# TensorE's order in a mixer step: the output projection in five longer pieces around the links of the block inverse

## The chip, the cores and the metric

The kernel runs on one core of one Trainium2 chip. The metric is the device time of one execution in microseconds (us), lower is better. Each time below is of a whole execution of the program, or of a stretch of its one profiled execution where that is said.

## What is computed

One layer of a hybrid encoder over `x` of 1024 tokens x 1024 features, float32:

```
h    = rms_norm(x, g_pre_mix);  proj = h @ w_in
A    = gated delta rule, 4 heads of 128, in chunks (conv + SiLU, L2-normed q, k)
         a_mat = eye + strict_lower(kbeta k^T * decay)
         u, w  = triangular_solve(a_mat, rhs)
         v_new = u - w state; o = q_dec state + qk v_new; state = state * g_last + k_dec^T v_new
B    = sliding-window attention, 8 heads of 64, 2 kv heads, learned sinks
x    = x + rms_norm(concat(A, B) @ w_out, g_post_mix)
h    = rms_norm(x, g_pre_ffn);  u = causal_conv3(h @ w_up) + b
out  = x + rms_norm((gelu(gate) * val) @ w_down, g_post_ffn)
```

The solve is done through an inverse of the unit lower triangular `a_mat`. The output projection is `concat(A, B) @ w_out`.

## The kernel before

The program has three blocks, one after another: the input projection, the mixer (`mix_block`) and the feed-forward part. The change touches the mixer alone.

The mixer works on 8 tiles of 128 tokens (T = 8), in steps t = 0 to 7, each a call of `step` on every engine. Steps 0, 1, 6 and 7 are written out, steps 2 to 5 are a hardware loop of two rounds of two steps. Step t holds four kinds of work:

- **b** functions: the recurrence of tile t (state, v_new, o), with PE lines L1457 (`b_ks`), L1463, L1469, L1476, L1482;
- **a** and **c** functions: for tile t + 1, all that does not need the state (the block inverse) and the attention;
- **d** functions with argument t - 1: the output projection of that tile (`d_mm`), of which the arguments are a half of the 1024 columns and the list of k blocks of 128 of the contraction. One k block is three matmuls of 128x512 in fp32r, L1542, L1543, L1544. The step with t = 0 has none of it;
- **d_tr2**, **d_norm** and the like for tile t - 2, and `a_norms` of tile t + 2: sums of squares as 8 matmuls with one column each (L1388; 16 in the trace, as the hardware splits each float32 matmul in two).

The inverse is built by doubling: six links n = 1 to 6, and each link is a chain across engines:

- PE `a_off(n)` (L1429): `low_t x inv` into PSUM bank a0; then VectorE (DVE) `a_off` (L1143) masks it into `off`;
- PE `a_inv(n)` (L1441, and L1443 for the sixth): `inv_t x off` into bank a2; then DVE `a_inv` (L1148) adds it to the inverse; the next `a_off` waits for it;
- PE `a_trinv(n)` (L1450) transposes the new inverse into bank a1, and ScalarE (ACT) copies it to `inv_t` (L954), for which `a_inv(n + 1)` waits.

Each engine has an order written out by hand in its `step`, and runs strictly in it. A piece of `d_mm` that stands between two links fills time in which PE would wait for DVE. Other fillers between links are attention's `c_trp` (L1514), `c_pv` (L1522), `c_scores` (L1507), and `d_tr2` (L1556). On DVE, `b_mix` (L1182, four SCALAR_TENSOR_TENSOR instructions) stands between `a_off(1)` and `a_inv(1)`; on GpSimd (POOL) `d_res` (L882) follows `a_init_t`. Waits go by counting semaphores:

```
after(pe, free["a0"], u, 2 + n)      # a_inv(n): DVE has made off
after(pe, free["a2"], u, n)          # a_off(n), n > 1: DVE has added link n - 1
after(pe, free["a2"], t)             # start of a step: the sixth link is in
```

Of the kernel before, what the change touches and what calls it, by code (L numbers as in the profile page):

```python
# [520 lines left out]
def after(eng, tally, t, k=None):  # L521

    value = tally.at(t, tally.per if k is None else k)
    if not isinstance(value, int) or value > tally.credit:
        eng.wait_ge(tally.sem, value)
# [17 lines left out]
def mix_block(nc, io, kept):  # L543
# [11 lines left out]
    with ExitStack() as ctx:  # L555
# [812 lines left out]
        def _(pe):  # L1368
# [14 lines left out]
            def a_norms(u):  # L1383
                after(pe, squared, u)
                after(pe, qkv_in, u)
                fill("a1", u, 1)
                for c in range(2 * H):
                    op = pe.matmul(ps["a1"][:, c:c + 1], squares[:, c], ones[:, 0:1], start=True, stop=True)  # L1388
                op.then_inc(full["a1"].sem, 1)
# [63 lines left out]
            def b_ks(t):  # L1453
                after(pe, st_set, t - 1)
                after(pe, e_free, t - 3)
                for h in range(H):
                    op = pe.matmul(bank("b0")[:, h], k_t[:, h], state[:, h], start=True, stop=True)  # L1457
                op.then_inc(full["b0"].sem, 1)

            def b_vnew(t):  # L1460
                after(pe, free["b0"], t, 1)
                for h in range(H):
                    op = pe.matmul(bank("b0")[:, h], inv_t[:, h], resid[:, h], start=True, stop=True)  # L1463
                op.then_inc(full["b0"].sem, 1)

            def b_o1(t):
                after(pe, o_set, t - 1)
                for h in range(H):
                    op = pe.matmul(bank("b1")[:, h], q_t[:, h], state[:, h], start=True, stop=True)  # L1469
                op.then_inc(full["b1"].sem, 1)  # L1470

            def b_ds(t):
                after(pe, free["b0"], t, 2)
                after(pe, kout_set, t)
                for h in range(H):
                    op = pe.matmul(bank("b0")[:, h], k_out[:, h], v_new[:, h], start=True, stop=True)  # L1476
                op.then_inc(full["b0"].sem, 1)

            def b_o2(t):
                after(pe, o1_set, t)  # L1480
                for h in range(H):
                    op = pe.matmul(bank("b1")[:, h], qk_t[:, h], v_new[:, h], start=True, stop=True)  # L1482
                op.then_inc(full["b1"].sem, 1)
# [64 lines left out]
            def d_tr2(v, t):  # L1548
                after(pe, st_set, t)
                after(pe, o_set, t)  # L1550
                after(pe, dh, v)
                after(pe, e_free, v - 1)
                for b in range(2):
                    for j in range(4):
                        k = 4 * b + j
                        op = pe.transpose(bank(f"b{b}")[:, j], y[:, k * P:(k + 1) * P], ident)  # L1556
                    op.then_inc(e_full.sem, 1)
# [42 lines left out]
            def step(t, par, n, a, d, e):  # L1600
                A = (lambda f, *w: f(t + 1, *w)) if a else (lambda f, *w: None)
                D_ = (lambda f, *w: f(t - 1, *w)) if d else (lambda f, *w: None)
                after(pe, free["a2"], t)
                b_ks(t)
                A(a_tr)
                b_vnew(t)
                A(a_sums)
                D_(d_tr, 1 - par)
                A(c_trq)
                b_o1(t)  # L1610
                A(a_trk)
                b_ds(t)
                A(c_trk)
                b_o2(t)
                A(a_kk)
                A(c_scores, 1 - par, 0)
                A(a_kq)
                D_(d_mm, 0, [0, 1, 2, 3])
                A(a_trl)
                D_(d_mm, 0, [4, 5, 6])  # L1620
                A(a_off, 1)
                D_(d_mm, 0, [7])
                A(a_inv, 1)
                D_(d_mm, 1, [0])
                A(a_off, 2)
                A(a_trinv, 1)
                A(c_trp, 0)
                A(a_inv, 2)
                D_(d_mm, 1, [1])
                A(a_off, 3)  # L1630
                A(a_trinv, 2)
                A(c_pv, 1 - par, 0)
                A(a_inv, 3)
                A(a_off, 4)
                A(a_trinv, 3)
                D_(d_mm, 1, [2])
                A(c_scores, 1 - par, 1)
                A(a_inv, 4)
                D_(d_mm, 1, [3])
                A(a_off, 5)  # L1640
                A(a_trinv, 4)
                if e:
                    d_tr2(t - 2, t)
                A(a_inv, 5)
                A(c_trp, 1)
                D_(d_mm, 1, [4])
                A(a_off, 6)
                A(a_trinv, 5)
                D_(d_mm, 1, [5, 6])
                if n:  # L1650
                    a_norms(t + 2)
                A(a_inv, 6)
                D_(d_mm, 1, [7])
                A(c_pv, 1 - par, 1)

            steps(pe, step)
            d_tr(T - 1, 1)
            d_mm(T - 1, 0, list(range(KD)))
# [466 lines left out]
```

## Time and profile before

| what | us |
|---|---|
| median of 3 runs (1460.33 to 1465.41) | 1465.1 |
| time of the profiled execution | 1462.3 |
| its span (first to last instruction) | 1460.5 |
| mixer steps 1 to 6, from L1457 to L1457, 382.36 to 670.12 | 287.76 |
| step 5 of them, from L1457 at 575.93 to L1457 at 624.34 | 48.41 |
| TensorE busy in the span | 1355.5 (93%) |
| mean granted TensorE clock, share of full speed | 0.965 |

The span is cut by engine and line. A row of the order-of-time view gives the start, the duration of the merged group, the engine, the line and the operation, and in brackets how long the engine sat idle just before it and which instruction ended that. A float32 matmul stands twice in the trace, so four heads give x8.

### The profile page before, as it was taken

The page shows a single profiled execution, that of the slowest core. Times are in us where ns is not written, and L with a number is a line of the kernel's source. Part 1 is how long each engine was busy: PE and PEld are TensorE (multiplying, and loading weights), DVE is VectorE, ACT ScalarE, POOL GpSimd, SP SyncE. Part 2 cuts the span into 40 slices and gives each one's busy share as a digit, 9 for nine tenths or more (in the row PEclk, how much of TensorE's full clock was granted, in tenths as well). Part 3 has the DMA queues.
Part 4 walks back from the last instruction along what each step waited for, and adds up shares of the span by engine and source line. Part 5 has one row for each costly group of instructions (what it writes and reads, how often), then busy time and mean ns, then how long its engine had stood idle before and what let it go on. Part 6 is the DMA issues. An engine that isn't in the chain of part 4 may idle for free.

```text
span 1460.5 us, 18291 instructions
## 1 busy us (share of the span) xinstructions
PE 1355.5 (93%) x6919; PEld 1145.0 (78%) x6919; DVE 720.7 (49%) x989; ACT 407.7 (28%) x672; POOL 198.9 (14%) x202
## 2 busy tenths in 40 slices
PE   5899999587999999998799999999999999999995
PEld 4788888476888788877588888888888888888884
DVE  5233444335645555564545626355454526445458
ACT  4221232324324333433433122212212121211212
POOL 1121000024313432341210000000000000000005
PEclk9999999778999999999799999999999999999998
DMA  7220331442102111201422111010111111010023
GB/s 238 91 97 40 103 88 57 124 166 66 37 23 73 37 58 50 72 15 44 134 73 80 36 57 57 29 57 29 57 57 57 34 52 57 29 57 29 29 97 134
DMA packets 63707, 99.39 MB, mean 68 GB/s; under 512 B 4111, under 2 KB 48815, under 8 KB 63663
## 3 DMA queue, kind: packets, MB, share of 16 engines
q1 hardware_dynamic: 63663, 98.80, 20.0%
q8 instruction: 28, 0.46, 0.1%
q14 instruction: 16, 0.13, 0.0%
HBM read 78.83 MB, written 19.96 MB: 68 GB/s over the span
## 4 chain that ended last, share of the span: by engine, by line
PE 48%; POOL 1%; DVE 1%; issue 1%; ACT 0%; POOLq 0%
PE f_ps_up L2038 11%; PE f_ps_up L2039 11%; PE f_ps_up L2040 11%; PE sums L2057 5%; PE sums L2058 5%; PE sums L2056 5%; POOL stage L1765 1%; POOL f_conv L1765 0%; DVE split L1963 0%; POOL f_stat L2022 0%; DVE f_w_lo L1904 0%; ACT f_w_hi L1836 0%; POOLq L1672 0%; DVE f_conv L1976 0%; DVE h_t L1956 0%
## 5 line engine op out<-in xcount | busy, mean ns | idle before, releaser
L2038 PE MATMUL f_ps_up<-split,f_w_hi 128*128 128x512 f32 x704 | 275.7, 392 | 2.2 <-DVE split L1963 2.2
L2039 PE MATMUL f_ps_up<-split,f_w_hi 128*128 128x512 f32 x704 | 275.3, 391 | 0.0
L2040 PE MATMUL f_ps_up<-split,f_w_lo 128*128 128x512 f32 x704 | 275.2, 391 | 0.0
L1909 DVE SCALAR_TENSOR_TENSOR f_conv<-f_ps_up,f_taps,f_conv 128x1023 f32<-128x1023 f32 x88 | 112.8, 1282 | 275.2 <-ACT f_conv L1840 269.7
L2038 PEld LDWEIGHTS f_ps_up<-split,f_w_hi 128*128 128x128 f32 x704 | 133.0, 189 | 30.8 <-DVE split L1963 2.0
L2040 PEld LDWEIGHTS f_ps_up<-split,f_w_lo 128*128 128x128 f32 x704 | 133.0, 189 | 27.8
L2039 PEld LDWEIGHTS f_ps_up<-split,f_w_hi 128*128 128x128 f32 x704 | 133.0, 189 | 27.5
L1840 ACT ACTIVATE f_conv<-f_ps_up,f_taps 128x1024 f32<-128x1024 f32 x44 | 53.2, 1209 | 325.9 <-PE f_ps_up L2040 325.9
L1921 DVE TENSOR_TENSOR h_t<-sums,h_t 128x512 f32<-128x512 f32 x176 | 116.3, 687 | 37.3 <-PE sums L2058 37.1
L2056 PE MATMUL sums<-f_w_hi,f_y_hi 128*128 128x512 f32 x320 | 124.5, 389 | 0.0
L2057 PE MATMUL sums<-f_w_lo,f_y_hi 128*128 128x512 f32 x320 | 124.5, 389 | 0.0
L2058 PE MATMUL sums<-f_w_hi,f_y_lo 128*128 128x512 f32 x320 | 124.5, 389 | 0.0
L2022 POOL TENSOR_TENSOR f_stat<-f_stat,f_power 128x1 f32<-128x1 f32 x8 | 5.4, 671 | 695.4 <-DVE f_stat L2006 695.4
L1904 DVE TENSOR_TENSOR f_w_lo<-stage,f_w_hi 128x2048 fp32r<-128x2048 f32 x33 | 75.6, 2290 | 49.0 <-ACT f_w_hi L1836 49.0
L474 PE MATMUL ps_g<-wbuf,tile_hi 128*128 128x512 f32 (+1 forms) x192 | 69.9, 364 | 6.4 <-DVE wbuf L409 6.4
L1429 PE MATMUL m_ps_a<-m_inv,m_low_t 128*128 128x128 f32 x384 | 57.5, 296 | 19.3 <-DVE m_inv L1148 17.0
L494 PE MATMUL ps_g<-h_hi,wbuf 128*128 128x512 f32 x192 | 74.8, 390 | 0.0
L496 PE MATMUL ps_g<-h_hi,wbuf 128*128 128x512 f32 x192 | 74.7, 389 | 0.0
L495 PE MATMUL ps_g<-h_lo,wbuf 128*128 128x512 f32 x192 | 74.7, 389 | 0.0
L1429 PEld LDWEIGHTS m_ps_a<-m_inv,m_low_t 128*128 128x128 f32 x384 | 50.7, 202 | 29.3 <-DVE m_inv L1148 25.4
L2056 PEld LDWEIGHTS sums<-f_w_hi,f_y_hi 128*128 128x128 f32 x320 | 60.1, 188 | 12.5
L2058 PEld LDWEIGHTS sums<-f_w_hi,f_y_lo 128*128 128x128 f32 x320 | 60.1, 188 | 12.5
(242 smaller groups left out, 2250.8 us busy)
## 6 DMA issues: line engine op xcount, KB each, us to landing
stage<-in_w_up SPq DMA_DIRECT2D x22, 1024.0 KB, 5.1
stage<-in_w_down SPq DMA_DIRECT2D x11, 1024.0 KB, 4.9
raw<-in_w_in SPq DMA_DIRECT2D x6, 1024.0 KB, 6.3
stage<-qkv SPq DMA_DIRECT2D x8, 768.0 KB, 4.2
qkv<-xin SPq DMA_DIRECT2D x11, 512.0 KB, 3.2
rows<-row SPq DMA_DIRECT2D x8, 644.0 KB, 3.2
stage<-rows SPq DMA_DIRECT2D x8, 644.0 KB, 4.7
xin<-in_x SPq DMA_DIRECT2D x8, 512.0 KB, 4.7
```

The source lines that it names most:

```text
L494: pe.matmul(bank, w_hi, h_hi[:, k, cols], start=(k == 0), stop=False)
L495: pe.matmul(bank, w_hi, h_lo[:, k, cols], start=False, stop=False)
L1429: op = pe.matmul(bank("a0")[:, h], low_t[:, h], inv[:, h], start=True, stop=True)
L1904: dve.tensor_tensor(w_lo[:, kind], raw[:, slot], w_hi[:, kind].bitcast(F32), ALU.subtract).then_inc(s_wlo, 1)
L1909: op = dve.scalar_tensor_tensor(conv[:, q, k:S], ps_up[:, q % 2, 0:S - k], taps[:, bass.ds(ct + (FTAPS - 1 - k) * 2 * FT, 1)], conv[:, q, ...
L1921: dve.tensor_tensor(cols, ps_dn[:, (2 * t + half) % 4], cols, ALU.add).then_inc(s_acc, 1)
L2038: pe.matmul(bank, hi, h_hi[:, k, cols], start=(k == 0), stop=False)
L2039: pe.matmul(bank, hi, h_lo[:, k, cols], start=False, stop=False)
L2040: op = pe.matmul(bank, lo, h_hi[:, k, cols], start=False, stop=(k == KD - 1))
L2056: pe.matmul(bank, y_of(0, last)[:, k, y], dn_w(0, kind)[:, k, cols], start=(k == 0), stop=False)
L2057: pe.matmul(bank, y_of(0, last)[:, k, y], dn_w(1, kind)[:, k, cols], start=False, stop=False)
L2058: op = pe.matmul(bank, y_of(1, last)[:, k, y], dn_w(0, kind)[:, k, cols], start=False, stop=(k == 1))
```

## The change

TensorE's order of the output projection's matmuls in a step is changed, and nothing else: no other engine's code, and no instruction's work. The calls of `d_mm` stood at ten places and stand at five:

| place in a step | k blocks before | k blocks after |
|---|---|---|
| between `a_kq` and `a_trl` | half 0: 0 to 3 | the same |
| ahead of `a_off(1)` | half 0: 4, 5, 6 | half 0: 4, 5, 6, 7 |
| ahead of `a_inv(1)` | half 0: 7 | none |
| ahead of `a_off(2)` | half 1: 0 | none |
| ahead of `a_off(3)` | half 1: 1 | half 1: 0, 1 |
| ahead of `a_inv(4)` | half 1: 2, ahead of `c_scores` | half 1: 2, 3, 4, behind `c_scores` |
| ahead of `a_off(5)` | half 1: 3 | none |
| ahead of `a_off(6)` | half 1: 4 | half 1: 5, 6, 7 |
| ahead of `a_norms` | half 1: 5, 6 | none |
| ahead of `c_pv(1)` | half 1: 7 | none |

```
--- before.py
+++ after.py
@@ -1617,40 +1617,35 @@
                 A(a_kq)
                 D_(d_mm, 0, [0, 1, 2, 3])
                 A(a_trl)
-                D_(d_mm, 0, [4, 5, 6])
+                D_(d_mm, 0, [4, 5, 6, 7])
                 A(a_off, 1)
-                D_(d_mm, 0, [7])
                 A(a_inv, 1)
-                D_(d_mm, 1, [0])
                 A(a_off, 2)
                 A(a_trinv, 1)
                 A(c_trp, 0)
                 A(a_inv, 2)
-                D_(d_mm, 1, [1])
+                D_(d_mm, 1, [0, 1])
                 A(a_off, 3)
                 A(a_trinv, 2)
                 A(c_pv, 1 - par, 0)
                 A(a_inv, 3)
                 A(a_off, 4)
                 A(a_trinv, 3)
-                D_(d_mm, 1, [2])
                 A(c_scores, 1 - par, 1)
+                D_(d_mm, 1, [2, 3, 4])
                 A(a_inv, 4)
-                D_(d_mm, 1, [3])
                 A(a_off, 5)
                 A(a_trinv, 4)
                 if e:
                     d_tr2(t - 2, t)
                 A(a_inv, 5)
                 A(c_trp, 1)
-                D_(d_mm, 1, [4])
+                D_(d_mm, 1, [5, 6, 7])
                 A(a_off, 6)
                 A(a_trinv, 5)
-                D_(d_mm, 1, [5, 6])
                 if n:
                     a_norms(t + 2)
                 A(a_inv, 6)
-                D_(d_mm, 1, [7])
                 A(c_pv, 1 - par, 1)
 
             steps(pe, step)
```

TensorE's order in the first step of the hardware loop, around the first link: L1429 is `a_off`, L1441 is `a_inv`, L1542 to L1544 are one k block. Before, from `a_off(1)` to `a_off(2)`:

```order
L1429 MATMUL m_ps_a<-m_inv,m_low_t 128x128 x4
L1542 MATMUL sums<-split,m_mix_hi 128x512
L1543 MATMUL sums<-split,m_mix_hi 128x512
L1544 MATMUL sums<-split,m_mix_lo 128x512
L1441 MATMUL m_ps_a<-m_off,m_inv_t 128x64 x4
L1542 MATMUL sums<-split,m_mix_hi 128x512
L1543 MATMUL sums<-split,m_mix_hi 128x512
L1544 MATMUL sums<-split,m_mix_lo 128x512
L1429 MATMUL m_ps_a<-m_inv,m_low_t 128x128 x4
```

And after, from the last k block ahead of `a_off(1)` to `a_off(2)`:

```order
L1542 MATMUL sums<-split,m_mix_hi 128x512
L1543 MATMUL sums<-split,m_mix_hi 128x512
L1544 MATMUL sums<-split,m_mix_lo 128x512
L1429 MATMUL m_ps_a<-m_inv,m_low_t 128x128 x4
L1441 MATMUL m_ps_a<-m_off,m_inv_t 128x64 x4
L1429 MATMUL m_ps_a<-m_inv,m_low_t 128x128 x4
```

`a_off(1)`, `a_inv(1)` and `a_off(2)` now follow each other with nothing between, and the k block that stood behind `a_off(1)` stands ahead of it.

The same engine in the same step, behind `a_off(6)`: L1450 is `a_trinv(5)`, L1388 `a_norms`, L1443 `a_inv(6)`, L1522 `c_pv(1)`. Before, from k block 5 on:

```order
L1542 MATMUL sums<-split,m_mix_hi 128x512
L1543 MATMUL sums<-split,m_mix_hi 128x512
L1544 MATMUL sums<-split,m_mix_lo 128x512
L1542 MATMUL sums<-split,m_mix_hi 128x512
L1543 MATMUL sums<-split,m_mix_hi 128x512
L1544 MATMUL sums<-split,m_mix_lo 128x512
L1388 MATMUL m_ps_a<-m_table,m_squares 128x1 x8
L1443 MATMUL m_ps_a<-m_inv_t,m_off 128x64 x4
L1542 MATMUL sums<-split,m_mix_hi 128x512
L1543 MATMUL sums<-split,m_mix_hi 128x512
L1544 MATMUL sums<-split,m_mix_lo 128x512
L1522 MATMUL m_ps_c<-m_v_b,m_p_t 128x64 x4
```

And after, from the last matmul of k block 7 on, with `a_off(6)` (L1429) behind it:

```order
L1544 MATMUL sums<-split,m_mix_lo 128x512
L1429 MATMUL m_ps_a<-m_inv,m_low_t 128x128 x4
L1450 MATMUL m_ps_a<-m_table,m_inv 128x128 x4
L1388 MATMUL m_ps_a<-m_table,m_squares 128x1 x8
L1443 MATMUL m_ps_a<-m_inv_t,m_off 128x64 x4
L1522 MATMUL m_ps_c<-m_v_b,m_p_t 128x64 x4
```

Behind `a_off(6)` no k block is left in the step: blocks 5, 6 and 7 all stand ahead of it.

## Rows read from the trace of the kernel before

**Rows 1.** The page: span, and TensorE's busy time, share and instructions.

```profile
span 1460.5 us, 18291 instructions
...
PE 1355.5 (93%) x6919; PEld 1145.0 (78%) x6919; DVE 720.7 (49%) x989; ACT 407.7 (28%) x672; POOL 198.9 (14%) x202
```

**Rows 2.** PE, step 5, first links: start, us, engine, line, operation [idle before].

```profile
591.73 0.48 PE L1542 MATMUL sums<-split,m_mix_hi 128*128 128x512 f32 x1
...
593.88 1.05 PE L1429 MATMUL m_ps_a<-m_inv,m_low_t 128*128 128x128 f32 x8
...
595.86 1.10 PE L1441 MATMUL m_ps_a<-m_off,m_inv_t 128*128 128x64 f32 x8 [0.22 <-DVE m_off L1143]
...
599.27 1.16 PE L1429 MATMUL m_ps_a<-m_inv,m_low_t 128*128 128x128 f32 x8 [1.57 <-DVE m_inv L1148]
```

**Rows 3.** PE in order of time, step 5, links three to six.

```profile
603.26 1.08 PE L1429 MATMUL m_ps_a<-m_inv,m_low_t 128*128 128x128 f32 x8
...
605.50 1.08 PE L1441 MATMUL m_ps_a<-m_off,m_inv_t 128*128 128x64 f32 x8
607.10 1.16 PE L1429 MATMUL m_ps_a<-m_inv,m_low_t 128*128 128x128 f32 x8 [0.52 <-DVE m_inv L1148]
...
610.10 1.00 PE L1441 MATMUL m_ps_a<-m_off,m_inv_t 128*128 128x64 f32 x8
...
611.81 1.16 PE L1429 MATMUL m_ps_a<-m_inv,m_low_t 128*128 128x128 f32 x8
...
616.18 1.05 PE L1429 MATMUL m_ps_a<-m_inv,m_low_t 128*128 128x128 f32 x8
...
620.62 1.08 PE L1443 MATMUL m_ps_a<-m_inv_t,m_off 128*128 128x64 f32 x8
```

**Rows 4.** `b_mix` and `d_res` of step 5, and `b_mix` of step 1.

```profile
595.58 3.30 DVE L1182 SCALAR_TENSOR_TENSOR m_mix_a<-stage,m_o_stat 128x128 f32<-128x128 f32 x4
...
595.57 2.38 POOL L882 TENSOR_TENSOR x_tile<-x_tile,m_y 128x1024 f32<-128x1024 f32 x1
...
402.35 1.13 DVE L1182 SCALAR_TENSOR_TENSOR m_mix_a<-stage,m_o_stat 128x128 f32<-128x128 f32 x4
```

**Rows 5.** PE, end of step 0, which has no pieces.

```profile
376.40 1.16 PE L1429 MATMUL m_ps_a<-m_inv,m_low_t 128*128 128x128 f32 x8
...
378.76 1.92 PE L1388 MATMUL m_ps_a<-m_table,m_squares 128*128 128x1 f32 x16 [0.77 <-ACT m_inv_t L954]
380.54 1.08 PE L1443 MATMUL m_ps_a<-m_inv_t,m_off 128*128 128x64 f32 x8
...
382.36 1.60 PE L1457 MATMUL sums<-m_state,m_k_t 128*128 128x128 f32 x8
```

**Rows 6.** PE, end of step 4, up to L1457.

```profile
573.41 1.08 PE L1443 MATMUL m_ps_a<-m_inv_t,m_off 128*128 128x64 f32 x8
...
575.93 1.11 PE L1457 MATMUL sums<-m_state,m_k_t 128*128 128x128 f32 x8
```

**Rows 7.** PE in order of time, step 7: `d_tr2`.

```profile
689.11 1.06 PE L1556 MATMUL sums<-m_table,m_y 128*128 128x128 f32 x8 [1.08 <-DVE m_y L1233]
```

**Rows 8.** Stretches L1443 to L1394, ends of steps: us, PE busy, PEclk.

```profile
425.42:432.84 7.42, 7.12 (x45) 0.77 0.00 0
474.23:482.92 8.69, 8.64 (x46) 0.61 0.01 2
524.48:531.95 7.47, 7.12 (x46) 0.77 0.00 1
573.41:579.25 5.84, 5.49 (x45) 1.00 0.00 0
620.62:628.06 7.44, 7.09 (x45) 0.77 0.00 0
```

**Rows 9.** PE, first link of step 0, which has no pieces.

```profile
352.18 2.08 PE L1429 MATMUL m_ps_a<-m_inv,m_low_t 128*128 128x128 f32 x8 [1.34 <-DVE m_inv L1137]
355.20 1.94 PE L1441 MATMUL m_ps_a<-m_off,m_inv_t 128*128 128x64 f32 x8 [0.95 <-DVE m_off L1143]
```

More of the change, by code:

```diff
@@ L1619, in step @@
                 A(a_trl)
-                D_(d_mm, 0, [4, 5, 6])
+                D_(d_mm, 0, [4, 5, 6, 7])
                 A(a_off, 1)
-                D_(d_mm, 0, [7])
                 A(a_inv, 1)
-                D_(d_mm, 1, [0])
                 A(a_off, 2)
@@ L1628, in step @@
                 A(a_inv, 2)
-                D_(d_mm, 1, [1])
+                D_(d_mm, 1, [0, 1])
                 A(a_off, 3)
@@ L1635, in step @@
                 A(a_trinv, 3)
-                D_(d_mm, 1, [2])
                 A(c_scores, 1 - par, 1)
+                D_(d_mm, 1, [2, 3, 4])
                 A(a_inv, 4)
-                D_(d_mm, 1, [3])
                 A(a_off, 5)
@@ L1645, in step @@
                 A(c_trp, 1)
-                D_(d_mm, 1, [4])
+                D_(d_mm, 1, [5, 6, 7])
                 A(a_off, 6)
                 A(a_trinv, 5)
-                D_(d_mm, 1, [5, 6])
                 if n:
@@ L1652, in step @@
                 A(a_inv, 6)
-                D_(d_mm, 1, [7])
                 A(c_pv, 1 - par, 1)
```

## The prediction

> **What bounds it.** The page comes first: TensorE (PE) is busy for 93% of the span [rows 1], so time can only be won or lost where PE waits or where its clock is low. Busy time doesn't tell what a reordering does, because the same matmuls run before and after. So the second view is PE in order of time, in one late step of the mixer, and there the reader should look at two things: the distance from the start of one link's group to the start of the next, and the idle time in brackets. Step 5 is such a step [rows 2, 3].
>
> Between `a_off(1)` and `a_off(2)` PE already waits: 0.22 us ahead of `a_inv(1)` and 1.57 us ahead of `a_off(2)` [rows 2]. Ahead of `a_off(3)`, `a_off(5)`, `a_off(6)` and `a_inv(4)` it doesn't wait; the one k block that stands in each of those gaps just fills it [rows 3]. A gap with no block shows what a link needs by itself: from `a_inv(3)` to `a_off(4)` it is 607.10 - 605.50 = 1.60 us, 0.52 of it idle [rows 3]. So a block in such a gap costs about 0.1 us, and a second one in the same gap costs its whole length. That length is read in rows 2: three blocks from 591.73 to 593.88 take 2.15 us, of which 0.08 is paid once by a piece, and 0.69 by each block.
>
> **The change, link by link**, against step 5. Each distance is from start to start.
>
> - `a_off(1)` stands behind a fourth block and starts 0.69 later. `a_inv(1)` waits for DVE's answer to it, so it is 0.69 later too, and the gap ahead of it is no longer filled. Whether `a_off(2)` is later is decided on DVE, where `b_mix` stands ahead of the addition for link 1. In step 5 `b_mix` takes 3.30 us, in step 1, where POOL has no `d_res`, 1.13 [rows 4]. The 2.17 more are about the 2.38 us of `d_res`, which starts in the same moment (595.57 and 595.58). I read that as VectorE standing still until POOL is through. If so, a `b_mix` that is issued 0.69 later ends when it ends now, and `a_off(2)` doesn't move: cost 0 in steps 2 to 6. In step 1 nothing covers it: +0.7, once.
> - `a_off(3)` had no idle time ahead of it [rows 3] and gets block 0 as a second one: +0.69.
> - `a_inv(4)` had none either, 3.00 us behind `a_off(4)`; it gets blocks 3 and 4 besides 2: 2 x 0.69 = +1.38.
> - `a_off(5)` loses its block: from 1.71 us to 1.60 [rows 3]: -0.11.
> - `a_off(6)` has one block and gets three: +1.38. That DVE's answer to `a_inv(5)` is long there then doesn't help: the gap was full.
> - From `a_off(6)` to `a_inv(6)` step 5 takes 620.62 - 616.18 = 4.44 us [rows 3] with two blocks. Step 0 has the new form, with none: 380.54 - 376.40 = 4.14, and in it `a_norms` waits 0.77 for ScalarE's copy out of bank a1 [rows 5]. A group that starts behind idle time is 0.1 longer (1.16 against 1.05), which the new place doesn't have: 4.04, so -0.40. Taking away 1.46 us of blocks wins only that, since the copy becomes the wait.
> - From `a_inv(6)` to the next step's L1457: 2.52 us with a block [rows 6], 1.82 without [rows 5]: -0.70.
>
> Sum for a step: 0.69 + 1.38 - 0.11 + 1.38 - 0.40 - 0.70 = +2.24 us. Step 6 has no `a_norms`, but the same copy then holds `a_inv(6)`; I take it as equal. Steps 1 to 6: 6 x 2.24 = 13.4, and 0.7 of step 1's first link. Step 7 has no links. There `d_tr2` waits 1.08 us for DVE [rows 7], and the change puts one block (0.69) of four ahead of it instead of behind, so its chain ends 0.7 earlier. Other engines' queues are not touched; DVE, ACT and POOL wait for PE in all these gaps, and the loads on SP's queue follow PE. **At a full clock: 13.4 + 0.7 - 0.7 = +13.4 us.**
>
> **The clock.** The stretches from L1443 to L1394 hold the same instructions at the end of each step. One took 5.84 us at a granted clock of 1.00, three about 7.45 at 0.77, one 8.69 at 0.61 [rows 8]: the clock fell from its upper level, 2.4 GHz, to the lower, 1.2 GHz, after the one-column matmuls of `a_norms`, and a fall costs 1.6 us, once 2.85. Four of the five ends have one already. The first link of step 0, which has no blocks either, ran its two groups in 2.08 and 1.94 us [rows 9] against 1.05 and 1.10 in step 5 [rows 2]: the lower level as well, after idle times of 1.34 and 0.95. The change makes steps 1 to 6 like that: after `a_off(1)` about 1.1 us idle, `a_inv(1)`, and about 1.8 idle. The dense blocks just ahead speak against a fall, the long thin stretch for one. Its bounds are no new fall (0) and one in each of six steps (9.6). I take four, since also the one end without a fall loses the blocks that stood around `a_norms`: 4 x 1.6 = +6.4.
>
> **Sum.** 1462.3 (the profiled execution, 2.8 below the median of the runs shown, 1465.1) + 13.4 + 6.4 = **1482 us**, slower by 1.35%.
>
> Two rules are weighed here. The Trainium skill's page "SBUF — State Buffer", section "SBUF: two separate sides", says that a GpSimd instruction and a VectorE instruction with two SBUF inputs exclude each other for a whole instruction rather than share. The trace agrees (2.17 us added beside 2.38), but an equal split would also give a longer `b_mix`; by the rule the first link costs nothing in five steps, by a split it costs 5 x 0.69 = 3.5 us. The page "TensorE: Matmul & The Clock Gate", section "Loop structure matters more than you think", advises back-to-back matmuls so that the array stays warm. Read on the pieces alone it speaks for this change, whose pieces are longer, and gives the first rival.
>
> **Rivals.**
>
> 1. *The clock is won back, not slower.* Three blocks in a row ahead of `a_off(6)` keep the clock up over `a_norms`, and the falls at four ends go: -(1.58 + 2.85 + 1.63 + 1.60) = -7.7 [rows 8], with no new ones. Then +13.4 - 7.7 = +5.7, 1468 us, within what is no change here. It decides from a gain of 6.1 us on. For it: the stretch without a fall came in a step like the others. Against it: all blocks now lie further from `a_norms`, and step 0, without blocks, is at the lower level in L1457 (1.60 against 1.11) [rows 5, 6]. Chance 0.07.
> 2. *`b_mix` isn't covered.* VectorE and POOL share, and `a_off(2)` comes 0.69 later in five steps: +3.5, 1486 us. The lengths in rows 4 speak against it. Chance 0.1.
> 3. *The clock falls in every step's first links*: +9.6 instead of +6.4, 1485 us; some falls of double length would lie on top. For it: rows 9. Chance 0.2.
> 4. *No new fall at all*, and the old ones stay: 1462.3 + 13.4 = 1476 us. For it: in both gaps a DVE wait absorbs part of a slow group. Chance 0.18.
>
> My forecast keeps 0.45.
>
> **Numbers.** A measurement of this kernel tells about 0.5% (7.3 us) from no change. Range: low end 1472, between cases 1 and 4, for pieces that cost a little less than read; high end 1489, cases 2 and 3 together (1462.3 + 13.4 + 9.6 + 3.5 = 1488.8). Slower by over 0.5% are all cases but the first and a small part of the fourth: 0.90; same 0.08; faster 0.02, for which nothing in the profile speaks.
>
> **What would show it.** In the new trace of step 5: `a_off(1)` to `a_off(2)` about 0.7 shorter with idle of about 1.1 and 1.8 in it, and `b_mix` about 2.6 long instead of 3.3; `a_inv(2)` to `a_off(3)` up 0.69; `a_off(4)` to `a_inv(4)` about 4.4; `a_inv(5)` to `a_off(6)` about 3.4; a wait ahead of `a_norms` for ACT (L954) of about 0.8; groups of L1429 near 2 us behind the first link where the clock falls. Step 5 from L1457 to L1457 should last about 50.7 us at full clock beside 48.41 now, more with a new fall. The forecast is wrong if those distances don't grow, if the stretches of rows 8 all come out near 5.8, or if another engine turns out to hold a link, such as DVE behind `c_max`, now that `c_scores` comes ahead of the blocks.

## The result, and the profile after

| what | before | changed |
|---|---|---|
| median of the runs | 1465.26 us (4 runs, 1460.33 to 1468.40) | 1489.76 us (4 runs, 1482.83 to 1493.68) |
| span of the profiled execution | 1460.5 us [rows 1] | 1490.3 us |
| ratio | | 1.0179, 95% interval 1.015 to 1.0208 |

The change makes the kernel slower by 24.5 us. The forecast was 1482 us with a range of 1472 to 1489. The direction was right; the size was too small, and the median lies just above the range. The profiled executions, which the rest of this section reads, lie a little further apart: 1462.3 and 1492.1 us.

The page of the changed kernel: span, TensorE's busy time, and the granted clock in 40 slices.

```profile
span 1490.3 us, 18291 instructions
...
PE 1376.3 (92%) x6919; PEld 1166.6 (78%) x6919; DVE 718.2 (48%) x989; ACT 406.6 (27%) x672; POOL 199.1 (13%) x202
...
PEclk9999999787999898898989999999999999999998
```

The span is 29.8 us longer and PE is *busier* by 20.8 us (1376.3 against 1355.5 [rows 1]), with the same 6919 matmuls. No work was added, so the matmuls themselves ran slower. That is the first sign that the clock took more than was forecast. In the clock's row, slices 14 to 19 (484 to 708 us) read 8, 9, 8, 8, 9, 8.

Steps 1 to 6, L1457 to L1457. The columns are us, PE busy and count, mean granted clock, DMA share and GB/s.

```profile
384.40:433.89 49.49, 44.97 (x311) 0.96 0.13 44
433.89:484.35 50.46, 45.26 (x317) 0.97 0.15 53
484.35:538.97 54.62, 49.89 (x318) 0.87 0.15 49
538.97:593.74 54.77, 49.91 (x318) 0.87 0.13 48
593.74:648.28 54.54, 49.83 (x317) 0.88 0.14 48
648.28:700.87 52.59, 47.90 (x302) 0.87 0.06 21
```

The six together take 316.47 us, against 287.76 before: +28.71. The rest of the kernel gives +2.04 up to step 1, -0.75 in step 7 and its tail, and -0.21 after it. The +2.04 is taken as no effect of the change: the code there is the same, and in the executions profiled below step 1 begins anywhere from 381.75 to 385.65 us. Steps 3 to 6 are the long ones, at a mean clock of 0.87 or 0.88. Step 2, at 0.97, takes 50.46.

PE in order of time in step 5, the groups of the links and `a_norms`; the step starts at 593.74.

```profile
613.64 1.05 PE L1429 MATMUL m_ps_a<-m_inv,m_low_t 128*128 128x128 f32 x8
615.55 1.10 PE L1441 MATMUL m_ps_a<-m_off,m_inv_t 128*128 128x64 f32 x8 [0.86 <-DVE m_off L1143]
618.30 2.08 PE L1429 MATMUL m_ps_a<-m_inv,m_low_t 128*128 128x128 f32 x8 [1.65 <-DVE m_inv L1148]
620.17 1.06 PE L1450 MATMUL m_ps_a<-m_table,m_inv 128*128 128x128 f32 x4
...
621.96 1.94 PE L1441 MATMUL m_ps_a<-m_off,m_inv_t 128*128 128x64 f32 x8
...
626.36 1.59 PE L1429 MATMUL m_ps_a<-m_inv,m_low_t 128*128 128x128 f32 x8
...
629.10 1.08 PE L1441 MATMUL m_ps_a<-m_off,m_inv_t 128*128 128x64 f32 x8
630.70 1.16 PE L1429 MATMUL m_ps_a<-m_inv,m_low_t 128*128 128x128 f32 x8 [0.52 <-DVE m_inv L1148]
...
635.09 1.00 PE L1441 MATMUL m_ps_a<-m_off,m_inv_t 128*128 128x64 f32 x8
636.61 1.16 PE L1429 MATMUL m_ps_a<-m_inv,m_low_t 128*128 128x128 f32 x8 [0.52 <-DVE m_inv L1148]
...
638.92 1.08 PE L1441 MATMUL m_ps_a<-m_off,m_inv_t 128*128 128x64 f32 x8
...
642.34 1.05 PE L1429 MATMUL m_ps_a<-m_inv,m_low_t 128*128 128x128 f32 x8
...
644.51 1.95 PE L1388 MATMUL m_ps_a<-m_table,m_squares 128*128 128x1 f32 x16 [0.68 <-ACT m_inv_t L954]
646.31 1.08 PE L1443 MATMUL m_ps_a<-m_inv_t,m_off 128*128 128x64 f32 x8
```

Read this beside [rows 2, 3]. Each distance from start to start:

| stretch | forecast | before | changed |
|---|---|---|---|
| `a_off(1)` to `a_off(2)` | 4.70 | 5.39 | 4.66, with 0.86 and 1.65 idle |
| `a_off(2)` to `a_off(3)` | 4.68 | 3.99 | **8.06** |
| `a_off(3)` to `a_inv(3)` | 2.24 | 2.24 | 2.74 |
| `a_off(4)` to `a_inv(4)` | 4.38 | 3.00 | 4.39 |
| `a_inv(4)` to `a_off(5)` | 1.60 | 1.71 | 1.52 |
| `a_off(5)` to `a_off(6)` | 5.75 | 4.37 | 5.73 |
| `a_off(6)` to `a_inv(6)` | 4.04 | 4.44 | 3.97, with 0.68 idle for ACT |

All but two rows come out within 0.1 us of the link-by-link working. The two others lie where the groups of L1429 and L1441 take 2.08 and 1.94 us instead of 1.05 and 1.08: the lower level of the clock. It lasts about 10 us there. The cost is taken against the two stretches at full clock, 4.68 and 2.21 us (the second as e1 below has it): 8.06 - 4.68 + 2.74 - 2.21 = 3.9 us.

`b_mix` on DVE and `d_res` on POOL in the same step.

```profile
615.33 2.58 DVE L1182 SCALAR_TENSOR_TENSOR m_mix_a<-stage,m_o_stat 128x128 f32<-128x128 f32 x4
...
614.63 2.35 POOL L882 TENSOR_TENSOR x_tile<-x_tile,m_y 128x1024 f32<-128x1024 f32 x1
```

`b_mix` is issued later and is shorter (2.58 against 3.30 [rows 4]); it ends 0.93 after `d_res`, as it did before, so `a_off(2)` isn't moved in the step. And `d_tr2` in step 7:

```profile
719.85 1.06 PE L1556 MATMUL sums<-m_table,m_y 128*128 128x128 f32 x8 [0.38 <-DVE m_y L1233]
```

Its wait is 0.38 instead of 1.08 [rows 7]: the block that was put ahead of it fills 0.7.

### The profile page after: what moved, and what is told of

It reads as the page before. It is cut to its first block, busy times and chain, and to the rows that moved or that the text cites. A ratio compares the mean times of both kernels' runs of the same rounds, so it can differ in the third digit from the quotient of the medians.

```text
span 1490.3 us, 18291 instructions
## 1 busy us (share of the span) xinstructions
PE 1376.3 (92%) x6919; PEld 1166.6 (78%) x6919; DVE 718.2 (48%) x989; ACT 406.6 (27%) x672; POOL 199.1 (13%) x202
## 4 chain that ended last, share of the span: by engine, by line
PE 47%; POOL 1%; DVE 1%; issue 1%; ACT 0%; POOLq 0%
PE f_ps_up L2033 11%; PE f_ps_up L2034 11%; PE f_ps_up L2035 11%; PE sums L2052 5%; PE sums L2053 5%; PE sums L2051 5%; POOL stage L1760 1%; POOL f_conv L1760 0%; DVE split L1958 0%; POOL f_stat L2017 0%; DVE f_w_lo L1899 0%; ACT f_w_hi L1831 0%; POOLq L1667 0%; DVE f_conv L1971 0%; DVE h_t L1951 0%
## 5 line engine op out<-in xcount | busy, mean ns | idle before, releaser
L1429 PE MATMUL m_ps_a<-m_inv,m_low_t 128*128 128x128 f32 x384 | 62.0, 312 | 23.7 <-DVE m_inv L1148 21.0
L1429 PEld LDWEIGHTS m_ps_a<-m_inv,m_low_t 128*128 128x128 f32 x384 | 56.0, 219 | 30.3 <-DVE m_inv L1148 25.3
L1143 DVE TENSOR_TENSOR m_off<-m_ps_a,m_table 128x512 f32<-128x512 f32 x48 | 33.2, 691 | 91.1 <-PE m_ps_a L1429 90.7
```

Of the source, the lines that this page charges most:

```text
L1429: op = pe.matmul(bank("a0")[:, h], low_t[:, h], inv[:, h], start=True, stop=True)
```

## The experiments

After the comparison two theories stood. **A**: the clock falls between the first links because PE idles there with nothing to fill the gaps. **B**: the falls come from lumping the later blocks. A *fall* below is a stretch in which the granted clock is at the lower of its two levels; the short ones last 3 to 4 us, some about 7, the long ones about 10. A *dummy block* is three matmuls of 128x512 whose result nobody reads. "By work" is what the distances of the links at full clock give, over about 1461 us; what the measured ratio has beyond it is put down to the clock, since the work is counted. The kernel before has falls of its own, so its excess is the zero of this scale. Each ratio is against runs of the kernel before on the same chip, and the runs below were made on four chips.

| run | first gaps | later blocks | by work | measured ratio (95%) |
|---|---|---|---|---|
| e1_first_links | empty | as before | 1.003 | 1.0019 (0.9997 to 1.0041) |
| e2_all_but_first_links | as before | as changed | 1.005 | 1.0083 (1.0054 to 1.0112) |
| e3_end_alone | as before | end moved | 1.004 | 1.0039 (1.0012 to 1.0065) |
| e4_dummy | dummy blocks | as changed | 1.008 | 1.0101 (1.0069 to 1.0134) |
| f1_changed_again | empty | as changed | 1.008 | 1.0170 (1.0142 to 1.0198) |
| f2_one_back | block 7 back | as changed | 1.008 | 1.0210 (1.0183 to 1.0237) |
| f3_links_and_end | empty | end moved | 1.007 | 1.0147 (1.0121 to 1.0174) |
| f4_spread | three blocks | one each | 0.993 | **0.9911** (0.9886 to 0.9936) |
| g1_pad_one | empty | as changed, +1 dummy | 1.011 | 1.0148 (1.0125 to 1.0171) |
| g2_pad_two | empty | as changed, +2 | 1.014 | 1.0179 (1.0158 to 1.0200) |
| g3_block_at_end | empty | as changed, 7 back | 1.008 | 1.0148 (1.0119 to 1.0176) |
| g4_links_and_middle | empty | middle lumped | 1.006 | 1.0146 (1.0122 to 1.0169) |
| h1_first_pad1 | empty | as before, +1 | 1.006 | 1.0117 (1.0087 to 1.0147) |
| h2_first_pad2 | empty | as before, +2 | 1.009 | 1.0124 (1.0102 to 1.0146) |
| h3_first_pad3 | empty | as before, +3 | 1.012 | 1.0175 (1.0149 to 1.0202) |
| h4_before_pad2 | as before | as before, +2 | 1.006 | 1.0109 (1.0075 to 1.0142) |

All edits are to TensorE's order in `step`.

### e1: only the first two gaps emptied

```
-                D_(d_mm, 0, [4, 5, 6])
+                D_(d_mm, 0, [4, 5, 6, 7])
                 A(a_off, 1)
-                D_(d_mm, 0, [7])
                 A(a_inv, 1)
-                D_(d_mm, 1, [0])
                 A(a_off, 2)
...
-                D_(d_mm, 1, [1])
+                D_(d_mm, 1, [0, 1])
                 A(a_off, 3)
```

> The kernel before, with only the first two links emptied: k block 7 of half 0 stands ahead of a_off(1), block 0 of half 1 ahead of a_off(3). Theory A (the clock falls between the first links because TensorE idles there with no block to fill the gap, and one such fall costs about 3.9 us and lasts about 9 us): full-clock terms +0.69 in each of 6 steps and 0.6 in step 1, +4.8 us; with falls in about four of six steps +15.6, so about 1485 us, and a_off(2) to a_inv(2) of 3.65 us where the clock is low. Theory B (the falls come from lumping the later blocks, 2 to 4 and 5 to 7, which leaves long thin stretches elsewhere): no falls here, +4.8 us, 1470 us.

Measured: 1464.69 us (10 runs), ratio 1.0019. Steps 2 to 5 in its profile, columns as above:

```profile
428.75:476.60 47.85, 43.76 (x319) 1.00 0.16 56
476.60:524.39 47.79, 43.74 (x318) 1.00 0.17 56
524.39:572.30 47.91, 43.77 (x319) 1.00 0.16 55
572.30:620.14 47.84, 43.80 (x319) 1.00 0.16 55
```

Each takes 47.8 to 47.9 us at a clock of 1.00. Theory A as it was put failed here: the gaps are empty, with idle times as in the changed kernel, and in steps 2 to 6 there isn't one fall. The profiled execution is the fastest of the ten (1458.38 us, clock 0.972 over the whole span); the other nine have 0.967 to 0.970 and will hold some falls, at places that no profile shows. As a whole the ten are like the kernel before (0.962 to 0.972).

### e2: everything but the first gaps

```
                 D_(d_mm, 0, [4, 5, 6])
                 A(a_off, 1)
                 D_(d_mm, 0, [7])
                 A(a_inv, 1)
                 D_(d_mm, 1, [0])
                 A(a_off, 2)
...                                  the rest as in the changed kernel
```

> The changed kernel with the first two gaps filled as before (block 7 ahead of a_inv(1), block 0 ahead of a_off(2), block 1 ahead of a_off(3)). Theory A: no fall between the first links; full-clock terms 13.4 - 4.8 = +8.6 us, and if the falls at the ends of steps are gone as in the changed kernel's trace (about -6), +2.6: 1467 to 1474 us. Theory B: the falls stay, 1480 us or more, with a_off(2) to a_inv(2) at 3.65 us in several steps.

Measured: 1474.45 us, 1.0083, just past the upper end of theory A's figure. In the profile a fall behind `a_off(1)` comes once in steps 1 to 6, and is short. Theory B failed too, then: lumping the later blocks doesn't bring the long falls while the gaps are filled.

### e3: the end alone

```
-                D_(d_mm, 1, [4])
+                D_(d_mm, 1, [4, 5, 6, 7])
                 A(a_off, 6)
                 A(a_trinv, 5)
-                D_(d_mm, 1, [5, 6])
                 if n:
                     a_norms(t + 2)
                 A(a_inv, 6)
-                D_(d_mm, 1, [7])
```

> The kernel before, with blocks 5, 6, 7 of half 1 moved ahead of a_off(6), behind block 4, and none behind a_off(6). Full-clock terms for a step: a_off(6) +2.07, a_inv(6) -0.40, end -0.65: +1.0, six steps +6. If moving them makes the falls at the ends of steps vanish (theory A's reading of the changed trace), -7 us on top: about 1464 us, no change. If the ends keep their falls (the other reading: they vanished in the changed kernel by the chance of where its falls between the links came), 1471 us.

Measured: 1467.33 us, 1.0039, which is its work. In its profile two of the five ends of steps have a fall, against four in the kernel before, but one short fall came behind `a_off(1)` of step 3, although its gaps are filled as before:

```profile
503.43 2.07 PE L1429 MATMUL m_ps_a<-m_inv,m_low_t 128*128 128x128 f32 x8 [1.56 <-DVE m_inv L1148]
```

In sum the time shows no gain. This speaks against the first rival of the prediction, by which three or more blocks in a row ahead of `a_off(6)` win the clock back.

### e4: dummy blocks in the empty gaps

```
+            def d_fill(t):
+                after(pe, st_set, t)
+                for m, w in ((mix_hi, w_hi), (mix_hi, w_lo), (mix_lo, w_hi)):
+                    pe.matmul(ps["b0"][:], m[:, 0], w[:, 0, 0:HALF], start=True, stop=True)
...
                 A(a_off, 1)
+                if a and d:
+                    d_fill(t)
                 A(a_inv, 1)
+                if a and d:
+                    d_fill(t)
                 A(a_off, 2)
```

> The changed kernel with three matmuls of 128x512 in fp32r, whose result nobody reads (they go to the idle bank b0), between a_off(1) and a_inv(1) and three between a_inv(1) and a_off(2), in steps 1 to 6. They are extra work, the output stays the reference's. Theory A: they fit into the idle time of about 1.0 and 1.8 us, keep the clock up, and the time falls from 1490 to 1467 to 1476 us although 36 matmuls are added. Theory B, and any theory by which the new order itself holds the links up: no faster than the changed kernel, 1490 us or more.

Measured: 1476.90 us, 1.0101, just past the range. It has 36 matmuls more than the changed kernel and is 0.7% faster than it. Steps 3 to 5:

```profile
479.52:529.80 50.28, 46.64 (x324) 0.98 0.16 54
529.80:580.54 50.74, 46.99 (x323) 0.97 0.15 52
580.54:631.16 50.62, 47.05 (x324) 0.97 0.15 52
```

50.3 to 50.7 us where the changed kernel has 54.5 to 54.8. No fall is left behind `a_off(1)`; the one at the step's start stays (mean clock 0.97 to 0.98). So filling the gaps alone gives back most of what the changed kernel loses beyond its work. What e1 showed has to be added: empty gaps let the clock fall, and don't force it. (The profiled execution is one of the two fastest of six, 1469.11 us against a median of 1476.90.)

### f1: the changed kernel again

> The changed kernel, unaltered, on the chip of the next three runs. The one-part kernels added up to about +1.0% where the whole change was +1.8%, so it has to be seen whether the whole is the same here. Theory A' (the whole change brings long stretches of low clock behind a_off(1) that no part brings alone): again +1.8%, with a low stretch of about 10 us behind a_off(1) in three or more of steps 2 to 6. Theory N (the chip of the first comparison was unlike this one): +1.0%, and few of them.

Measured: 1488.13 us, 1.0170, beside the other runs of that chip. Steps 3 to 5:

```profile
481.00:535.73 54.73, 50.03 (x318) 0.88 0.15 49
535.73:590.64 54.91, 50.02 (x319) 0.87 0.13 48
590.64:645.29 54.65, 49.91 (x318) 0.87 0.13 48
```

Long falls in steps 3 to 6 again, at the same steps as in the first profile, and almost at the same place: they begin 23.6 to 24.1 us into the step (23.5 to 23.7 in the first), 0.6 to 1.1 us ahead of `a_off(2)`. Theory A' held. The parts (1.0019 and 1.0083) don't add up to the whole.

### f2: one block back

```
-                D_(d_mm, 0, [4, 5, 6, 7])
+                D_(d_mm, 0, [4, 5, 6])
                 A(a_off, 1)
+                D_(d_mm, 0, [7])
                 A(a_inv, 1)
```

> The changed kernel with one block put back: block 7 of half 0 ahead of a_inv(1). The gap ahead of a_off(2) stays empty. Full-clock terms 13.4 - 0.7 = +12.7 us. Theory A' with the reason that two idle times with only a_inv(1) between them make the clock fall: no long falls, ratio 1.009. If the one idle time ahead of a_off(2), now about 2.3 us, is enough: 1.018 as the changed kernel.

Measured: 1491.39 us, 1.0210; the lower of the two figures was missed and the upper exceeded. PE in step 5:

```profile
611.69 1.05 PE L1429 MATMUL m_ps_a<-m_inv,m_low_t 128*128 128x128 f32 x8
...
613.65 1.10 PE L1441 MATMUL m_ps_a<-m_off,m_inv_t 128*128 128x64 f32 x8 [0.20 <-DVE m_off L1143]
617.03 2.08 PE L1429 MATMUL m_ps_a<-m_inv,m_low_t 128*128 128x128 f32 x8 [2.28 <-DVE m_inv L1148]
...
620.68 1.94 PE L1441 MATMUL m_ps_a<-m_off,m_inv_t 128*128 128x64 f32 x8
```

The first gap is full again (0.20 idle); the second holds the whole idle time, 2.28 us, and the long fall is there with `a_off(2)` at 2.08 us. So the falls don't need an empty gap ahead of `a_inv(1)`. No run fills the gap ahead of `a_off(2)` alone.

### f3: first gaps and end

> The kernel before with the first two gaps emptied (as in the run that emptied them alone) and blocks 5 to 7 ahead of a_off(6) (as in the run that moved the end alone); the middle as before. Full-clock terms 4.8 + 6 = +10.8 us, 1.007. If the long falls need the emptied gaps and the end, but not the middle, they come here too: 1.015 or more. If parts only add up: 1.0019 x 1.0039 = 1.006.

Its edit is that of e1 and e3 together. Measured: 1484.92 us, 1.0147, twice the sum of its parts. In the profile the fall comes in steps 3 to 6 but is a short one, over `a_off(2)` to `a_inv(2)` (3.65 us instead of 2.32, +1.3). It begins 0.1 to 0.45 us ahead of `a_off(2)`, where the long ones begin 0.6 to 1.1 ahead of it. This is the fastest of its five executions (1477.39 us), so the median one lost more than its profile shows.

### f4: the opposite of the change

```
-                D_(d_mm, 1, [0])
+                D_(d_mm, 1, [0, 1, 2])
                 A(a_off, 2)
...
-                D_(d_mm, 1, [1])
+                D_(d_mm, 1, [3])
                 A(a_off, 3)
                 A(a_trinv, 2)
                 A(c_pv, 1 - par, 0)
                 A(a_inv, 3)
+                D_(d_mm, 1, [4])
                 A(a_off, 4)
                 A(a_trinv, 3)
-                D_(d_mm, 1, [2])
                 A(c_scores, 1 - par, 1)
                 A(a_inv, 4)
-                D_(d_mm, 1, [3])
+                D_(d_mm, 1, [5])
                 A(a_off, 5)
...
-                D_(d_mm, 1, [4])
+                D_(d_mm, 1, [6])
                 A(a_off, 6)
                 A(a_trinv, 5)
-                D_(d_mm, 1, [5, 6])
+                D_(d_mm, 1, [7])
                 if n:
                     a_norms(t + 2)
                 A(a_inv, 6)
-                D_(d_mm, 1, [7])
```

> The opposite of the change: half 1 in six pieces, where the trace of before has idle time. Blocks 0, 1, 2 ahead of a_off(2) (1.57 us idle there in steps 2 to 6), then one each ahead of a_off(3), a_off(4), a_off(5), a_off(6) and a_norms, none ahead of c_scores and c_pv. By the link model: c_scores -0.70, c_pv -0.70, a_norms -0.40, a_off(4) +0.08 in each of six steps, and +1.38 once in step 1, which has no such idle time: -8.9 us, ratio 0.994. If the clock falls more often with fewer blocks around a_norms (theory of the clock at the ends), 0.998 or above.

Measured: 1449.00 us, 0.9911: faster than the kernel before, 13.6 us by the medians of that chip. The model gave 0.994, and left out step 7, where it saves 1.25 us. Steps 2 to 5:

```profile
429.73:475.12 45.39, 43.94 (x319) 1.00 0.17 59
475.12:521.92 46.80, 45.59 (x319) 0.96 0.18 57
521.92:567.32 45.40, 43.95 (x319) 1.00 0.17 58
567.32:614.11 46.79, 45.58 (x319) 0.96 0.16 56
```

45.39 at full clock, where e1 has 47.8: fewer blocks now stand where PE had nothing to wait for. In steps 3 and 5 a short fall at the step's start adds 1.4 us.

### g1 and g2: the changed kernel, padded

```
                 D_(d_mm, 0, [0, 1, 2, 3])
+                if a and d:
+                    d_fill(t)
                 A(a_trl)
```

g2 has `d_fill(t)` twice.

> The changed kernel with three more matmuls of 128x512 (one block's worth, into the idle bank b0, read by nobody) ahead of a_trl in steps 1 to 6: +0.69 us of work in each, +4.1 us, far from the empty gaps and inside a dense piece. Theory L (the long falls come again in each step because a step with them, 54.6 to 54.9 us, has just the length that brings them to the same place): the pad changes the length, so the falls move or stop and the kernel gets faster or stays, ratio 1.008 to 1.017, although it does more. Theory O (the order alone brings a long fall in each step): slower by the pad, 1.020 or more, with long falls in steps 3 to 6.

> The same with two blocks' worth, +8.3 us of work. Theory L: other places for the falls than with one, ratio 1.010 to 1.020. Theory O: 1.023 or more, with long falls in steps 3 to 6.

Measured: g1 1482.45 us, 1.0148; g2 1486.90 us, 1.0179. Steps 2 to 5 of g1:

```profile
433.44:488.61 55.17, 50.55 (x322) 0.87 0.14 48
488.61:539.75 51.14, 46.30 (x321) 0.97 0.16 53
539.75:591.18 51.43, 46.45 (x320) 0.96 0.15 51
591.18:642.31 51.13, 46.34 (x321) 0.97 0.14 51
```

Four microseconds of work that nobody needs don't make the changed kernel slower (1.0148 against 1.0170, with intervals that overlap; the five runs of g1 are 1478.97 to 1483.55 us, the six of f1 1482.33 to 1492.10). One long fall is left, in step 2; steps 3 to 5 have none. g2's profile has three falls behind `a_off(1)`, in steps 2, 3 and 6, all short. Theory O, the order alone, asked for 1.020 and 1.023 or more, with long falls in steps 3 to 6, and is out. Theory L, that it hangs on the length of the step, stands.

### g3 and g4: end and middle

g3 has block 7 of half 1 back behind `a_inv(6)`. g4 is e1 with the middle lumped:

```
-                D_(d_mm, 1, [2])
                 A(c_scores, 1 - par, 1)
+                D_(d_mm, 1, [2, 3, 4])
                 A(a_inv, 4)
-                D_(d_mm, 1, [3])
                 A(a_off, 5)
...
-                D_(d_mm, 1, [4])
                 A(a_off, 6)
```

> The changed kernel with block 7 of half 1 back behind a_inv(6), as before the change. Full-clock terms: -0.69 ahead of a_off(6), +0.70 at the end, 0 in sum. Theory E (in the changed kernel each long fall behind a_off(1) follows a short one at the start of the same step, which comes because no block stands behind a_norms; it delays a_off(1) by 1.3 us and brings the other): with the block back both are rarer, ratio 1.008 to 1.013. If the end has no part in it: 1.017.

> The kernel before with the first two gaps emptied and the middle lumped (blocks 2, 3, 4 ahead of a_inv(4), none ahead of a_off(5) and a_off(6)); the end as before (5, 6 ahead of a_norms, 7 ahead of c_pv). Full-clock terms: 0.69 + 1.38 - 0.19 - 0.46 = +1.4 for a step, +9.1 with step 1's 0.6, ratio 1.006. Theory E: no long falls, 1.004 to 1.008. Theory O in the form that emptied gaps and any long piece bring them: 1.015.

Measured: g3 1482.56 us, 1.0148; g4 1482.34 us, 1.0146. Theory E, that a fall at the step's start brings the one behind `a_off(1)`, gave at most 1.013 and 1.008 and missed both. Where the blocks at the end stand doesn't decide whether falls come: g4, whose end is as in the kernel before, has two long ones, and g3 has four that are shorter. One part of the theory was not refuted. In the profiles the falls behind `a_off(1)` come in steps that began at the lower level (g4, steps 2 and 4, long) and in steps that didn't (g4, steps 3, 5 and 6; g3, steps 3 and 5), but the latter are all short or of about 7 us. Over all profiles there are 15 long falls (four each in the changed kernel, f1 and f2, one in g1, two in g4), and every one stands in a step that began at the lower level. That alone doesn't bring them: steps 3 to 6 of g1 began so too, with the same gaps empty, and have no fall behind `a_off(1)`.

### h1 to h4: the length of the step

h1, h2 and h3 are e1 with one, two and three dummy blocks ahead of `a_trl`; h4 is the kernel before with two.

> Only the first two gaps emptied, and one dummy block (0.69 us, result unread) ahead of a_trl in steps 1 to 6: work +4.1 us beside the unpadded one's +0.2% (ratio 1.005 by work alone). Theory L (the length of the step decides when the empty place comes, and so whether the clock falls in it): stretches of low clock behind a_off(1) appear in at least one of the three padded kernels, with a ratio 0.5% or more above work alone. Theory M (the other moved blocks bring them): none in any, ratio 1.003 to 1.007.

> The same with two dummy blocks, +8.3 us of work. By work alone 1.0076. Theory L: as for one, in at least one of the three; Theory M: 1.006 to 1.010.

> The same with three dummy blocks, +12.4 us of work, which makes the step at full clock about as long as the changed kernel's. By work alone 1.0105. Theory L: here the falls should be most like the changed kernel's, 1.015 or more; Theory M: 1.009 to 1.012.

> The kernel before with two dummy blocks ahead of a_trl: +8.3 us of work, gaps filled as before. Both theories: no long low stretch behind a_off(1), ratio 1.004 to 1.008. If long ones appear here, the emptied gaps are not what lets the clock fall.

Measured: h1 1475.95 us, 1.0117; h2 1478.53, 1.0124; h3 1485.40, 1.0175; h4 1475.85, 1.0109. Steps 2 to 5 of h3:

```profile
432.08:484.02 51.94, 48.17 (x327) 0.95 0.14 52
484.02:535.04 51.02, 47.38 (x328) 0.97 0.16 52
535.04:586.10 51.06, 47.44 (x327) 0.97 0.15 52
586.10:638.61 52.51, 48.95 (x327) 0.94 0.14 50
```

And of h4, whose gaps are filled:

```profile
429.48:477.91 48.43, 45.29 (x324) 1.00 0.17 56
477.91:528.74 50.83, 48.00 (x324) 0.94 0.16 53
528.74:580.16 51.42, 48.51 (x323) 0.93 0.14 51
580.16:631.56 51.40, 48.49 (x323) 0.93 0.15 51
```

Dummy blocks alone were added to e1, whose profile had no fall behind `a_off(1)`, and all three padded kernels have falls behind `a_off(1)`: two in h1, four in h2, five in h3, none of them long. Theory L held by its figures, with h3 as slow as was expected of it. h4 refutes half of the common expectation: with the gaps filled as before the clock still falls over `a_off(2)` in steps 3, 4 and 5 once the step is 1.4 us longer (1.0109, not 1.008 at most). Its 1.4 us of idle time ahead of `a_off(2)` are enough for a short fall. Beyond its work h4 lost 0.5%, as much as h1 to h3 (0.3 to 0.6%), so in these four the loss came with the dummy blocks, whether the gaps were empty or filled. What filled gaps did in all six kernels that have them (before, e2, e3, e4, f4, h4) is to have no long one in steps 1 to 6.

## Why the prediction was wrong

**The links.** The sum of distances held. From the rows above and the steps of e1 at full clock it comes to 0.69 + 1.39 - 0.19 + 1.36 - 0.47 - 0.70 = 2.08 for a step, less 0.07 for two stretches that came out a little shorter (`a_off(1)` to `a_off(2)`, and `a_off(3)` to `a_inv(3)`): 2.0, forecast 2.24. That is 12.9 for the six with step 1's 0.6, and -0.75 in step 7: +12.1 us, forecast 13.4. The three waits that were to take up a difference did: `b_mix` in the first link of steps 2 to 6, the copy by ACT ahead of `a_norms` (0.68 against 0.8 forecast), and step 7's gap. One figure was misread: the 48.41 us of step 5, and with them the 50.7 forecast for a step at full clock, hold 1.2 us of a fall: from `a_inv(6)` to the next L1457 step 5 took 3.72 us (620.62 to 624.34), step 4 only 2.52. The sum doesn't use them.

**VectorE and POOL.** The second rival, a shared port that slows both, would have made `b_mix` end later. It ended 0.93 us behind `d_res` as before. The rule of the Trainium skill, page "SBUF — State Buffer", section "SBUF: two separate sides", is that one of the two engines stands still for the other's whole instruction. The trace agrees: `b_mix` got shorter by just the 0.7 us by which it was issued later, and `d_res` kept its length (2.35 us against 2.38).

**The clock.** The step that failed is the term "I take four: 4 x 1.6 = +6.4", and in it the size. Four new falls came, in steps 3 to 6, but the count was luck: four was a choice between 0 and 6, its stated reason was about the ends of steps, and kernels with the same gaps empty had from none (e1) to five (h3). The price was taken from falls at the ends of steps, where the low level passes over a few groups and is gone. In the link chain it stayed about 10 us, and covered all of `a_off(2)` to the middle of link 3: 3.9 us each, 15.6 for four. It is the length that makes the price, not the place: the short falls of f3 in the same chain cost 1.3 each. Steps 1 to 6 measured +28.7, of which 12.9 is the links, so 15.8 is clock against the 6.4 of the forecast; at the starts and ends of steps the changed kernel has as many falls as the kernel before, five in each profile, one of them double. The bound that I had set, 9.6, was built from the same wrong price. Between the two profiled executions (+29.8, forecast +19.8) that is nearly the whole of the miss. The medians lie 24.5 apart, so other executions lost less to the clock, and 3.0 of the 7.7 us by which the median exceeds 1482 are the base: the sum started from the profiled 1462.3, and the median before is 1465.26.

The rows that could have warned were there. In step 0 [rows 9] the low level held through two whole groups and the idle time between them, which I cited for the fall and didn't use for its length. The trace has it at the lower level for 10.24 us, as long as the falls that came:

```profile
352.08:362.32 10.24, 7.64 (x32) 0.50 0.17 47
```

**The reason for the falls** was also too simple. The prediction has it that the emptied gaps bring them. e4 shows that filling the gaps takes them away; e1, h1 to h3 and g1 show that with empty gaps something else decides whether they come, which dummy blocks far from the gaps change. Padding brought falls (h3: 1.0175 where its work is 1.012) or took long ones away (g1). The pads all stood at one place, ahead of the links, so the length of the step isn't separated from what else they change, such as the work just ahead of the links and how late in the step these come. In f1 and in the first profile they came at the same place of four steps in a row. That a step with a long fall gets just the length that brings the next one there is argued from this, not shown by itself.

**The other rivals.** The first (clock won back) is what e3 speaks against. The third (a fall in every step), at 1485 us, was nearer in sum and for a wrong reason: it had six cheap falls for four dear ones. The fourth (none) describes e1, which only has a part of the change.

The page "TensorE: Matmul & The Clock Gate" of the Trainium skill, section "HAM oscillation — how this bites in real kernels", tells of a kernel in which a wait for DMA of some 3 to 5 us between bursts of matmuls throttles the array again each time, so that every burst starts cold. The waits here are shorter, 0.86 and 1.65 us, and for VectorE. Behind them the traces show a cold start in steps 3 to 6 of the changed kernel (`a_off(2)` at 2.08 us) and none in its step 2 or in e1 (1.16 us).

**What stays open.** Why a fall comes in one step and not in the next, and why it is long in some kernels and short in others. The long ones (about 10 us) all began 0.6 to 1.1 us ahead of `a_off(2)`, the short ones from 0.45 us ahead of it to 1 us behind, and some of about 7 us (g3, g4, h1) began 1.0 to 1.3 us behind it. No run set that distance on purpose, and filled gaps were never seen with a fall as early as the long ones. Whether the fall at a step's start, which all long ones have before them, takes part in bringing them was not tested by itself. The profile shows one execution of each kernel: how often its pattern comes is known only from the spread of the times (1482.33 to 1492.10 for f1).

## What to carry to other kernels

In a chain of dependent work over engines, put one independent matmul piece into each wait and measure by the distance from group to group: the first piece in a gap cost 0.1 us here, each further one its full 0.69. Spread pieces by the idle time shown in the trace (f4: three ahead of `a_off(2)`, where 1.57 us were idle, one each in the other gaps, none ahead of `c_scores` and `c_pv`), which took 0.9% off the kernel while lumping put on 1.8%. Price a fall of the clock by how long the low level lasts in rows like those where it would come: short falls cost 1.6 us at the end of a step and 1.3 in the chain, the long ones 3.9.

## What the runs showed of the hardware

- With the same instructions and nearly the same idle times ahead of them (0.86 and 1.65 us; 0.86 and 1.45), TensorE ran `a_off(2)` at 2.4 GHz in one kernel (e1, 1.16 us) and at 1.2 GHz in another that was longer by dummy work elsewhere (h3, 2.08 us in steps 2 to 4). A reordering can't be judged by its gaps alone; executions of the same kernel differ too (1482.33 to 1492.10 us at 0.960 to 0.952 for f1).
- Adding 18 unneeded matmuls to the changed kernel (g1) didn't slow it, and adding 36 in its gaps (e4) gave back 0.7% (1.0101 against 1.0170).
- The low level lasted about 10 us behind `a_off(1)` in the changed kernel although PE was busy for 9.1 of 10.1 us from 617.3 on; being busy didn't end it at once.
